# Group norm moved into the recurrence, update forms in four banks, projection opened with the memory rows

**Profiler page.** The page is one execution under the profiler, slowest core; times in us unless marked ns, Lnnn a source line. Parts: engine busy times, 40 slices in busy tenths (PEclk is TensorE's granted clock), DMA queues, the critical chain, the costliest instruction groups (busy, mean ns, idle before and its releaser), DMA issues.

```text
span 2302.6 us, 36127 instructions
## 1 busy us (share of the span) xinstructions
PE 2126.8 (92%) x15532; PEld 1155.6 (50%) x15673; DVE 1130.3 (49%) x1684; ACT 823.4 (36%) x1330; POOL 273.2 (12%) x342
## 2 busy tenths in 40 slices
PE   6898889999999998899889999998998888999998
PEld 3556554444444343788634444454465435444444
DVE  3865764454433378444444545333537455555221
ACT  4324763322222654222233223233325434332122
POOL 2221331000001010222110000011002213000000
PEclk8998999999999999999989999998999999999999
DMA  5442002333223212000023332331320021333220
GB/s 133 127 132 73 2 1 74 110 102 99 92 91 106 77 56 73 3 22 4 3 55 110 92 110 72 124 135 56 106 95 14 5 85 45 95 106 105 97 92 37
DMA packets 203843, 173.61 MB, mean 75 GB/s; under 512 B 20416, under 2 KB 179332, under 8 KB 203684
## 3 DMA queue, kind: packets, MB, share of 16 engines
q1 hardware_dynamic: 202778, 170.34, 24.4%
q10 hardware_dynamic: 906, 0.96, 0.2%
HBM read 169.18 MB, written 2.10 MB: 74 GB/s over the span
## 4 chain that ended last, share of the span: by engine, by line
PE 77%; DVE 11%; ACT 6%; issue 4%; POOL 1%; SPq 1%; DMA 0%; POOLq 0%; DVEq 0%; ACTq 0%
PE banks L1101 45%; PE banks L1144 16%; PE banks L1392 5%; ACT w_hi L1632 1%; PE banks L1182 1%; DVE w_lo L2149 1%; POOL arena L952 1%; PE banks L1404 1%; ACT arena L1737 1%; PE banks L1202 1%; PE banks L1561 1%; PE banks L1159 1%; DVE banks L2247 1%; PE banks L1155 1%; PE banks L1115 1%
## 5 line engine op out<-in xcount | busy, mean ns | idle before, releaser
L1101 PE MATMUL banks<-arena,w_hi 128*128 128x512 bf16 (+3 forms) x2053 | 601.0, 374 | 5.5 <-DVE arena L2169 3.3
L2149 DVE TENSOR_TENSOR w_lo<-wring,w_hi 128x2048 bf16<-128x2048 f32 (+3 forms) x162 | 356.1, 2199 | 473.3 <-ACT w_hi L1632 469.6
L1632 ACT ACTIVATE w_hi<-wring 128x2048 f16<-128x2048 f32 (+3 forms) x162 | 294.8, 1822 | 461.5 <-PE banks L1144 266.2
L1101 PE MATMUL banks<-arena,w_lo 128*128 128x512 f16 (+1 forms) x1056 | 394.8, 374 | 3.3 <-issue 0.2
L1144 PE MATMUL banks<-arena,w_hi 128*128 128x512 f16 (+1 forms) x1179 | 354.8, 380 | 11.0 <-DVE xT L2226 4.4
L1101 PEld LDWEIGHTS banks<-arena,w_hi 128*128 128x128 f16 x2112 | 206.7, 98 | 246.0 <-DVE arena L2169 5.6
L1101 PE MATMUL banks<-h_hi,w_hi 128*128 128x512 f16 (+1 forms) x680 | 261.6, 385 | 13.5 <-DVE h_lo L2169 8.6
L1101 PE MATMUL banks<-h_hi,w_lo 128*128 128x512 f16 (+1 forms) x680 | 260.5, 383 | 2.7 <-issue 0.4
L952 POOL TENSOR_TENSOR arena<-arena,ntmp 128x512 f32<-128x512 f32 (+1 forms) x80 | 101.9, 1274 | 1300.2 <-ACT ntmp L1662 1294.5
L1101 PE MATMUL banks<-h_lo,w_hi 128*128 128x512 bf16 (+1 forms) x635 | 243.4, 383 | 0.0
L1144 PE MATMUL banks<-arena,w_lo 128*128 128x512 f16 x608 | 230.9, 380 | 2.0
(11 more groups left out here) (373 smaller groups left out, 2651.4 us busy)
## 6 DMA issues: line engine op xcount, KB each, us to landing
wring<-in_w_ffn_in SPq DMA_DIRECT2D x88, 512.0 KB, 5.1
wring<-in_w_ff SPq DMA_DIRECT2D x32, 1024.0 KB, 5.2
wring<-in_w_ffn_out SPq DMA_DIRECT2D x20, 1024.0 KB, 5.1
wring<-in_rw_w_in SPq DMA_DIRECT2D x11, 1024.0 KB, 5.2
wring<-in_w_in SPq DMA_DIRECT2D x11, 1024.0 KB, 5.1
wring<-in_nsa_w_in SPq DMA_DIRECT2D x7, 1024.0 KB, 5.3
wring<-in_w_mem_kv SPq DMA_DIRECT2D x4, 1024.0 KB, 5.2
wring<-in_w_o SPq DMA_DIRECT2D x4, 1024.0 KB, 5.0
```

Of the source, the lines that this page charges most:

```text
L1101: last = mm(v, p[0], p[1], start=(i == 0), stop=(i == len(prods) - 1))
L1632: A(w_hi[:, at[0] % NSPLIT, 0:w["size"]], wring[:, w["slot"], 0:w["size"]], ACT.Copy).then_inc(split_hi, 1)
L2149: V.tensor_tensor(w_lo[:, sl, 0:w["size"]], wring[:, w["slot"], 0:w["size"]], w_hi[:, sl, 0:w["size"]], ALU.subtract).then_inc(split_lo, 1)
```

**Starting point.**

| | us |
|---|---|
| median of three executions (2302.42 to 2311.01) | 2306.91 |
| the profiled execution's own time | 2304.52 |
| its span | 2302.6 |
| TensorE busy | 2126.8 |
| VectorE busy | 1130.3 |
| ScalarE busy | 823.4 |
| GpSimd busy | 273.2 |

**Reference program.**

```
step: sa = state @ a_t
      state = state * w_t + sa (x) b_t + v_t (x) k_t     # per head, 64 x 64
      y_t = state @ r_t
mean = mean(y over the 64 features of a head); var = mean((y - mean)^2)
y = (y - mean) * rsqrt(var + 64e-5)
y = y * lnx_w + lnx_b
mix = (y + bonus) * g                                    # 768 features
x = x + concat([mix, cross]) @ w_o                       # cross: 256 features, memory attention
```

**Patch.**

1. **Values centred as they are turned.** "tokv" turns v with `centre` (identity minus 1/64 within a head) in place of the identity. The state and y then have no mean over a head's features, and the sums for the mean and VectorE's centring go away.
2. **Group norm chunk by chunk.** In round c the squares of chunk d's y are taken by ScalarE before the levels, summed by one `blockones` product of 384 columns into bank 7 in level 1 (`gn_squared`), Ln and Exp follow the Y copies of levels 1 and 2, and VectorE applies the root, the gain and the shift after levels 2, 3 and 4. The fp16 part of chunk d is written in the next round ahead of the levels, the rest after its level 1. In round 0 VectorE makes (bonus + lnx_b) * g and ScalarE g * lnx_w. The parts lie in the space of k and v. For chunk 7 all this follows the ninth round.
3. **Update forms in four banks.** The form added to T goes to bank 2 + h, its transpose to bank 4 + h. TensorE issues both halves of the first, then both of the second; VectorE adds each alone (192 columns, four instructions a level). "eye" comes before "tokv". The next level's Y waits only for T.
4. **Ninth round** without state update.
5. **The projection opens with memory rows.** Tiles 0 to 3 take feature tiles 6 and 7 first (6 products each), the first tile before chunk 7's `gn_squared` and three behind it; then all wait for `gn_lo` of all chunks.

```
+        centre = distc[:, :, :].rearrange("p t n -> p (t n)")[:, 0:HD]
...
+            link(nc.gpsimd.tensor_scalar(centre, eye2[:], -1.0 / HD, None, ALU.add))
...
+            def gn_squared(d):
+                pe.wait_ge(gn_square, d + 1)
+                mm(jn(bank[7][:, 0:384]), blockones[:], chunk(kkT, d), start=True, stop=True).then_inc(gn_sum, 1)
+            def wo_mem(early):
+                for t, v, prods in early:
+                    opened(t)
+                    for i, p in enumerate(prods):
+                        arrived(p[2])
+                        mm(v, p[0], p[1], start=(i == 0), stop=False, skip_group_check=True)
...
-                    pe.wait_ge(rc_v, RC_V.at("t51", d))
+                    pe.wait_ge(rc_v, RC_V.at("t51b", d))
+                    if d:
+                        pe.wait_ge(gn_root, d)
...
-                if d >= 0:
+                if 0 <= d < NCH - 1:
...
-                pe.wait_ge(rc_a, RC_A.at("tokb", c))
-                tok(c, vT7, bank[4])
                 pe.wait_ge(rc_a, RC_A.at("tokk", c))
                 pe.wait_ge(rc_p, 6 * c + 1)
                 small_mm(bank[5], Al(0), lambda hs, j: eye2[hs, :]).then_inc(rc_t, 1)
+                pe.wait_ge(rc_a, RC_A.at("tokb", c))
+                tok(c, vT7, bank[4], lambda hs: centre[hs, :])
                 for l in range(1, 6):
                     pe.wait_ge(rc_p, 6 * c + l + 1)
                     for h in range(2):
-                        pe.wait_ge(rc_v, RC_V.at(f"t{l - 1}{h}" if l > 1 else "t0", c))
+                        pe.wait_ge(rc_v, RC_V.at(f"t{l - 1}{h}a" if l > 1 else "t0", c))
                         small_mm(bank[h], Al(l), Tg(0), half[h], 3 * h).then_inc(rc_t, 1)
+                    if l == 1 and d >= 0:
+                        gn_squared(d)
                     for h in range(2):
                         pe.wait_ge(rc_a, RC_A.at(f"y{l}{h}", c))
                         if l < 5:
-                            small_mm(bank[2 + h], Tg(1), Y, half[h], 3 * h)
-                        small_mm(bank[2 + h], Y, Tg(1), half[h], 3 * h, 192).then_inc(rc_t, 1)
+                            if l > 1:
+                                pe.wait_ge(rc_v, RC_V.at(f"t{l - 1}{h}b", c))
+                            small_mm(bank[2 + h], Tg(1), Y, half[h], 3 * h).then_inc(rc_t, 1)
+                    for h in range(2):
+                        if l == 5:
+                            pe.wait_ge(rc_v, RC_V.at(f"t{l - 1}{h}b", c))
+                        small_mm(bank[4 + h], Y, Tg(1), half[h], 3 * h).then_inc(rc_t, 1)
...
+            wo_mem(wo_early[0:1])
+            gn_squared(NCH - 1)
+            wo_mem(wo_early[1:])
-            gemm(wo_jobs[1], dict(j="gn", c=0, k=JP, sem=gn_lo))
+            pe.wait_ge(gn_lo, NCH)
+            for t, sums_, _, v in wo_jobs[1][0:EARLY]:
+                for i, p in enumerate(sums_[0][1]):
+                    last = mm(v, p[0], p[1], start=False, stop=(i == 3 * JP - 1), skip_group_check=True)
+                last.then_inc(acc_full, 1)
+            gemm(wo_jobs[1][EARLY:])
... ScalarE, round c, ahead of and within the levels
+                if c:
+                    gn_squares(c - 1)
+                if c > 1:
+                    gn_high(c - 2)
...
+                    if c == 0:
+                        for j in ((0,), (1,), (2,), (3,), (4, 5))[l - 1]:
+                            act.wait_ge(gn_shift, j + 1)
+                            A(gT[:, j, :], gT[:, j, :], ACT.Copy, scale=col("rw_lnx_w", j)).then_inc(gn_gain, 1)
+                    elif l == 1:
+                        gn_logs(c - 1)
+                    elif l == 2:
+                        gn_roots(c - 1)
+            gn_squares(NCH - 1)
+            gn_high(NCH - 2)
+            gn_logs(NCH - 1)
+            gn_roots(NCH - 1)
+            gn_high(NCH - 1)
... VectorE, round c, within the levels
+                    for f_, w_ in (("a", 0), ("b", 1)):
+                        for h in range(2):
+                            if l == 5 and w_ == 0:
+                                continue
+                            dve.wait_ge(rc_t, RC_T.at(f"t{l}{h}{f_}", c))
+                            dve.wait_ge(rc_v, RC_V.at(f"t{l - 1}{h}{f_}" if l > 1 else "t0", c))
+                            t_, b_ = T2[:, h, w_, :], bank[2 + 2 * w_ + h][:, 0:192]
+                            if l < 5:
+                                V.tensor_tensor(t_, t_, b_, ALU.add).then_inc(rc_v, 1)
...
+                    if d < 0 and l <= 3:
+                        gn_shifts(2 + l)
+                    if d >= 1 and l == 1:
+                        gn_rest(d - 1)
+                    if d >= 0 and l == 2:
+                        gn_rooted(d)
+                    if d >= 0 and l == 3:
+                        gn_gained(d)
+                    if d >= 0 and l == 4:
+                        gn_shifted(d)
+            d = NCH - 1
+            gn_rest(d - 1)
+            gn_rooted(d)
+            gn_gained(d)
+            gn_shifted(d)
+            gn_rest(d)
```

More of the change, by code:

```diff
@@ L703, in block_stack @@
         pc = sb("pc", [P, JP, NCH])
[L705 to L711, removed]
+        mix = [arena[:, b * S:(b + JP) * S].bitcast(dt).rearrange("p (k w) -> p k w", k=JP)[:, :, 0:S]
+               for b, dt in ((6, F16), (12, BF16))]
+        chunk = lambda v, d: v[:, :, d * CH:d * CH + CH]
         jn = lambda v: v.rearrange("p (j n) -> p j n", j=JP)
@@ L729, in block_stack @@
         state = sb("state", [P, JP, HD])
-        wo_jobs[1] = residual(a["w_o"][1], hT, KC)
+        EARLY = NBANK
+        wo_jobs[1], wo_early = [], []
+        of_mix = lambda p_, k: mix[p_][:, k, :] if k < JP else hT[p_][:, k, :]
+        for c0 in range(0, D, M):
+            w = columns(a["w_o"][1], c0, M)
+            for c in range(M // P):
+                t = tile("v")
+                v = bank[t.bank][:]
+                until_tile(w, t)
+                prods = lambda ks: [(w[a_][:, k, c * P:c * P + P], of_mix(b_, k), w, k) for k in ks
+                                    for a_, b_ in (("hi", 0), ("hi", 1), ("lo", 0))]
+                if len(wo_early) < EARLY:
+                    wo_early.append((t, v, prods((6, 7))))
+                    wo_jobs[1].append((t, [(v, prods(range(JP)))], c0 // P + c, v))
+                else:
+                    wo_jobs[1].append((t, [(v, prods(range(KC)))], c0 // P + c, v))
         ffn.append(swiglu(1))
@@ L1968, in _, with gn_squares, gn_logs, gn_roots @@
             act.wait_ge(att_out, mem1[-1]["out0"] + 1)
+            def gn_squares(d):
+                act.wait_ge(rs_v, RS_V.at("y", d))
+                A(chunk(kkT, d), chunk(rT, d), ACT.Square).then_inc(gn_square, 1)
+            def gn_logs(d):
+                act.wait_ge(gn_sum, d + 1)
+                A(chunk(bT, d), jn(bank[7][:, 0:384]), ACT.Ln, scale=1.0 / HD, bias=eps[:, 2:3]).then_inc(gn_log, 1)
+            def gn_roots(d):
+                act.wait_ge(gn_log, d + 1)
+                A(chunk(bT, d), chunk(bT, d), ACT.Exp, scale=-0.5).then_inc(gn_root, 1)
+            def gn_high(d):
+                act.wait_ge(gn_out, d + 1)
+                A(chunk(mix[0], d), chunk(rT, d), ACT.Copy).then_inc(mix_hi, 1)
             for c in range(NCH + 1):
@@ L2603, in _ @@
                     dve.wait_ge(rs_v, RS_V.at("s", d))
-                if not prep:
-                    break
+                else:
+                    for j in range(3):
+                        gn_shifts(j)
                 dve.wait_ge(rc_p, 6 * c + 1)
```

100 lines of the change are left out of this document (36 added, 64 removed).

**Outcome.** The kernel now needs 1.5% less time.

The changed kernel took 2271.28 us, the median of four executions (2269.90 to 2276.14), beside 2308.05 for the kernel before (2302.42 to 2311.01, four): a ratio of 0.985, 95% interval 0.9831 to 0.9868. The forecast was 2269 us. The profiled execution took 2270.67 us; the one before, 2304.52.

A forecast was written before the change was run, and what follows sets the result against it. TensorE's queue was taken as the path, with a 32 us hole at the group norm. Tail 30.1, levels 4.7 and eye 1.6 gave 36.4 us off 2304.5: 2268.1, median 2270.5, stated as 2269; range 2260 to 2279.

The forecast's parts named there:

- Tail: From the last y product through group norm and projection to the feed-forward's first product: 30.1 us less.
- The chain of 6.3 us: Last chunk's norm, from y's last product until TensorE may go on: 6.3 us, 0.3 of it not covered by memory-row products.
- The full clock that I gave the projection: Projection behind the last chunk's norm: no idle above some 1.5 us, so TensorE's clock stays at 1.00.
- Levels 2 to 4: Recurrence levels: 2.39 us each instead of 2.65, with TensorE waiting 0.29 us for ScalarE's copy of Y.
- Level 1: Level with the sum product: 2.85 us, as 0.70 + 0.74 = 1.44 takes the place of 0.99.
- The sum: Tail 30.1, levels 4.7, eye 1.6: 36.4 us less, 2268.1 for the profiled execution; 2.4 higher, 2270.5, for the median.
- The way back: Array's return from whole to 64x64 pieces behind level 1's sum product: bounds 0 and 0.22 us, taken as 0.
- Level 5: Last level of a round: its transposed form waits for both Y copies, 1.34 plus 0.70, 2.04 us.
- "eye": Ahead of the levels: eye issued 0.70 us earlier frees 0.25 us of T2's wait in each of seven rounds.
- Round 0: First round: levels 0.95 us shorter without a sum product; T2 some 0.2 us late behind three shifts.
- The cover of ScalarE's queue: Ahead of the levels: ScalarE's work ends 0.3 us before the first Y copy is wanted; uncovered, at most 0.5 lost per round.
- the recurrence gives nothing: Rival: added hand-overs eat the recurrence's 6.3 us or a little more, only the tail counts, 2274 to 2276 us; chance 0.16.

The follow-up runs named there:

- The small sum product: The changed kernel with each sum of squares as two 64x64 products instead of one 128x128 product: median 2273.99 us, ratio 0.9865.

**Why the prediction was right, and where it was not.**

The direction, the order of size and the tail were right; the recurrence gave two thirds of what was forecast (4.3 of 6.3 us). The time was 2.3 us low on the median.

- **Tail: right.** 29.95 us against 30.1. The chain of 6.3 us was 6.56 (0.26 instead of 0.2 for the result, 0.67 instead of 0.59 from root to gain, the rest in hand-overs), all under memory rows but 0.34, forecast 0.3. The full clock that I gave the projection was there, and the run with the rows late shows that without them the clock would have cost 2.8 us.
- **Levels 2 to 4: right.** 2.39 to 2.40 against 2.39, released by ScalarE's copy, not VectorE. The run with more VectorE work confirms that its queue has room.
- **Level 1: the step that was mis-sized.** "Going back is in no row; its bounds are 0 and the 0.22 us that a small product takes to come out, and I take 0, since the loads run ahead." The sum had 0.74 us for the sum product between small ones, 0.64 of issue and 0.10 for all the rest. It took 0.99: 0.15 from the last small start to the first pass, 0.43 from there to the second pass, 0.42 from there to the first update form. In the small cut the passes start 0.32 apart and the forms follow in 0.32. So each of the two passes cost 0.10 more than its columns, on top of 0.15 going in, and the forms behind, which start from a standstill, lost 0.05 more. Level 1 was 3.14 instead of 2.85, and 7 x 0.29 = 2.0 us went there. The way back by itself, about 0.1, lay inside my bounds of 0 and 0.22; what failed is the single 0.10, which the rows ask for twice, once for going in (0.15 between starts) and once for the dearer first pass (0.54 against 0.43), and the 0 behind it. The small sum product gives all of it back and a little more (0.37 in level 1), so it is the form of the product and not the sum itself. The rule of the Trainium skill ("TensorEngine Tiling (Array Packing)", Key Properties), that a change of tiling mode drains the engine, would have put 1.5 us more into my sum. The trace agrees in that products stand apart on both sides of the sum product; that the drain alone makes up the cost is not shown.
- **Level 5**: 2.06 against 2.04, the wait for both copies as described.
- **"eye"**: 0.32 us a round against 0.25; T2 now follows the state step at once, so nothing of the wait was left.
- **Round 0**: forecast 0.95 - 0.2 = 0.75 (the forecast's own terms, 12.60 less 11.60, would give 1.00 for the 0.95). Measured are 0.42: the second round's first Gram product starts 23.02 us behind the first one's, 23.44 before. T2 starts 0.5 us later behind the first Gram product than before (8.77 us, not 8.27), not 0.2. VectorE and GpSimd of the changed kernel:

```profile
932.88 2.65 DVE L2636 SCALAR_TENSOR_TENSOR arena<-arena,cols 128x512 f32<-128x512 f32 x3
935.45 0.55 DVE L2686 TENSOR_TENSOR arena<-arena,eye 128x384 f32<-128x384 f32 x1
```

```profile
930.75 2.91 POOL L1036 TENSOR_TENSOR arena<-arena,masks 128x384 f32<-128x384 f32 x3 [2.72 <-DVE arena L2629]
```

  Three shifts took 2.65 us, where 2.1 were forecast. The first alone took 1.32, beside the GpSimd products that end at 933.66; the other two took 0.74 each, as in the earlier trace rows.
- **The cover of ScalarE's queue** held: in level 1 too the first Y copy starts 0.60 us behind its product's first pass (1035.41 against 1034.81).

Added up: -0.32 x 7 for the levels, +0.07 x 7 for "eye", -0.33 for round 0 and +0.12 for a longer round 2 that only the kernel before had (25.38) make -2.0 us, and 6.3 - 2.0 = 4.3 was measured. Of the rivals, "the recurrence gives nothing" was right in one thing, that the way back and the stops cost something; the rest of what it feared did not come. That the median of the first runs lay so near (2271.3 against 2270.5 by the sum) owes something to luck: the profiled execution was 2.6 us above the sum (2270.67 against 2268.1), and the 2.4 us that I added to get from it to the median came out as 0.6.

**What to carry to other kernels.**

Work put into the slack of a bound engine's round costs what it puts into that engine's own queue, and there its shape counts as well as its length: keep extra products in the cut of the array that their neighbours use. A wait set ahead of a side product stalls everything behind it in the queue, so put such a product where its inputs and its bank have long been free. And when a chain can't be hidden, cover it with products that were due later anyway: of the 8.0 us that this gave here, 2.8 were the clock that they keep up.

**What was unexpected of the hardware.**

- A product over the whole array between 64x64 ones costs 0.36 us a round more than the same sum in 64x64 pieces, although only two passes of 384 columns are moved.
- VectorE's product of two SBUF tiles took 1.00 us beside a GpSimd product of the same kind and 0.56 alone.
- TensorE's granted clock falls behind some pauses and not behind the same ones in another kernel: 0.60 and 0.56 against 1.00 over 4 us, worth 1.7 and 2.75 us. An edit worth 2 us (the small sum product) can vanish in it, so edits of this size are to be judged by the time of their own stage.
